# Two operands of the matmuls at other addresses: the turned rows 128 bytes on, the activation tiles 256 bytes on

## The edit

Two gaps of 32 float32 per partition (128 bytes) are declared, one ahead of `xT` and one ahead of `act`. `xT`, `h`, `tmp` and `gB` move on by 128 bytes, `act` by 256. The two tiles that share the place of `tmp` (`pair` and `tok_l`) are moved with it. The block of vectors (`vT`) is cut from 768 to 680 values, so everything behind it (`ident`, `ones`, `wsT`, `wr`, `wk`, `st` and others) begins 96 bytes earlier than before. `raw`, `whi`, `wlo`, `big`, and the two tiles of the experts that lie over `xT` (`more_raw`, `third`) stay.

```diff
--- before.py
+++ after.py
@@ -31,6 +31,8 @@
 RING = 4
 SLOTS = 6
 BANK = 512
+XT_GAP = 32
+ACT_GAP = 32
 ds = bass.ds
 
 
@@ -144,12 +146,14 @@
         raw = sb("raw", [P, RING, PANEL])
         whi = sb("whi", [P, 2, PANEL], F32R)
         wlo = sb("wlo", [P, 2, PANEL], F32R)
+        xT_gap = sb("xT_gap", [P, XT_GAP])
         xT = sb("xT", [P, KT * 2 * TM], F32R)
         h = sb("h", [P, TOK, D])
         tmp = sb("tmp", [P, TOK, D])
         gB = sb("gB", [P, D])
+        act_gap = sb("act_gap", [P, ACT_GAP])
         act = sb("act", [P, 2, 2, T], F32R)
-        vT = sb("vT", [P, 6, P])
+        vcol = sb("vT", [P, 5 * P + 3 * CT + KT])
         ident = sb("ident", [P, P])
         ones = sb("ones", [P, P])
         wsT = sb("wsT", [P, HEADS, P])
@@ -170,7 +174,7 @@
         more_raw = nc.alloc_sbuf_tensor_at("more_raw", [P, SLOTS - RING, PANEL], F32, offset=arena_at + 4 * (BIG + (RING + 2 + 2) * PANEL))
         third = nc.alloc_sbuf_tensor_at("third", [P, 2, PANEL], F32R, offset=arena_at + 4 * (BIG + (SLOTS + 2 + 2) * PANEL))
         row_scr = xT[:, (SLOTS - RING) * PANEL:(SLOTS - RING) * PANEL + TOK * D]
-        pair = nc.alloc_sbuf_tensor_at("pair", [P, 2, CT, T], F32R, offset=arena_at + 4 * (BIG + (RING + 4) * PANEL + KT * 2 * TM + TOK * D))
+        pair = nc.alloc_sbuf_tensor_at("pair", [P, 2, CT, T], F32R, offset=arena_at + 4 * (BIG + (RING + 4) * PANEL + KT * 2 * TM + TOK * D + XT_GAP))
         uext = big[:, 0:KT * EXT].rearrange("p (k c) -> p k c", k=KT)
         conv_at = KT * EXT + 32
         cv = big[:, conv_at:conv_at + KT * T].rearrange("p (k c) -> p k c", k=KT)
@@ -194,7 +198,7 @@
         moe_o = nc.alloc_sbuf_tensor_at("moe_o", [P, 2 * D], F32, offset=arena_at + 4 * 2 * KT * P)
         orow, gF = moe_o[:, 0:D], moe_o[:, D:2 * D]
         tH = nc.alloc_sbuf_tensor_at("tok_h", [P, TOK * D], F32R, offset=arena_at + 4 * 2 * KT * P)[:, :].rearrange("p (t d) -> p t d", t=TOK)
-        tL = nc.alloc_sbuf_tensor_at("tok_l", [P, TOK * D], F32R, offset=arena_at + 4 * (BIG + (RING + 4) * PANEL + KT * 2 * TM + TOK * D))[:, :].rearrange("p (t d) -> p t d", t=TOK)
+        tL = nc.alloc_sbuf_tensor_at("tok_l", [P, TOK * D], F32R, offset=arena_at + 4 * (BIG + (RING + 4) * PANEL + KT * 2 * TM + TOK * D + XT_GAP))[:, :].rearrange("p (t d) -> p t d", t=TOK)
         h_rows = nc.dram_tensor("h_rows", [T, D], F32, kind="Internal").ap()
         rowA, rowB = h[:, 0, :], h[:, 1, :]
         osq = [tmp[:, 1, 2 * DE:2 * DE + BANK], tmp[:, 1, 2 * DE + BANK:2 * DE + 2 * BANK], wk[:, BANK:2 * BANK], wk[:, 2 * BANK:3 * BANK]]
@@ -217,7 +221,6 @@
         V_DW = P
         V_CW2 = 5 * P
         V_FG2 = V_CW2 + 3 * CT
-        vcol = vT[:, :, :].rearrange("p r c -> p (r c)")
 
         diag = tmp[:, 0, 0:PE_LAST * P].rearrange("p (k c) -> p k c", c=P)
         sq_acc = tmp[:, 1, 3 * BANK:4 * BANK]
@@ -1502,7 +1505,7 @@
             v.wait_ge(root_ready, 1)
             V.reciprocal(st[:, RS + 1:RS + 2], st[:, RT + 1:RT + 2]).then_inc(scale_ready, 1)
             v.wait_ge(vec_turned, 1)
-            V.tensor_copy(vT[:, 0, :], ps[:, 5, 0:P]).then_inc(vec_ready, 1)
+            V.tensor_copy(vcol[:, 0:P], ps[:, 5, 0:P]).then_inc(vec_ready, 1)
             v.wait_ge(scale_ready, 3)
             scale_chunk(1, 0)
             scale_meta(2)
@@ -1521,8 +1524,8 @@
                 V.scalar_tensor_tensor(out=row_pair(k, 1), in0=turned_pair(k), scalar=vcol[:, V_PRE + k:V_PRE + k + 1],
                                        in1=row_pair(k, 0), op0=ALU.mult, op1=ALU.subtract).then_inc(xlo_ready, 1)
             v.wait_ge(vec_turned, 2)
-            V.tensor_copy(flat(vT[:, 1:5, :])[:, 0:TAPS * KT], ps[:, 2, 0:TAPS * KT])
-            V.tensor_copy(vT[:, 5, 0:3 * CT + KT], ps[:, 3, 0:3 * CT + KT]).then_inc(vec_ready, 1)
+            V.tensor_copy(vcol[:, V_DW:V_DW + TAPS * KT], ps[:, 2, 0:TAPS * KT])
+            V.tensor_copy(vcol[:, V_CW2:V_CW2 + 3 * CT + KT], ps[:, 3, 0:3 * CT + KT]).then_inc(vec_ready, 1)
 
             v.sem_inc(glu_done, 2)
             v.wait_ge(pad_ready, 1)
```

## The computation

```python
# first block
u = rms_norm(concat(meta, x), norm_mix_pre)
u = conformer_conv(u, ...)              # u @ w_in (2048 x 4096), gate, 31-tap depthwise conv,
                                        # layer norm, silu, @ w_out (2048 x 2048)
h = h + rms_norm(u, norm_mix_post)
u = swiglu(rms_norm(h, norm_ffn_pre), ffn_w_gate, ffn_w_up, ffn_w_down)   # 2048 x 5632, 5632 x 2048
h = h + rms_norm(u, norm_ffn_post)
# second block
proj = rms_norm_2(h, norm_mix_g) @ w_in                                   # 2048 x 9216
y_conv = short_conv_mixer(b_c, c_c, h_c, conv_w) @ w_up_conv
y_sgu = spatial_gating_mixer(z_s, ...) @ w_up_sgu
h = h + (g_conv * y_conv + g_sgu * y_sgu) @ w_out
h = h + hierarchical_moe(rms_norm_2(h, norm_ffn_g), ...)                  # 16 experts, 2 of a group for a row
return rms_norm_2(h, norm_final_g)
```

## Baseline

| what | before |
|---|---|
| time, median of 3 runs (lowest to highest) | 2221.39 us (2220.92 to 2221.42) |
| span of the profiled execution | 2219.5 us |
| TensorE busy (matmul, weight load) | 2201.7 us (99%), 1904.6 us (86%) |
| VectorE, ScalarE, GpSimd busy | 73%, 55%, 11% |
| granted TensorE clock | 9 tenths or more in all 40 slices |
| memory traffic | 235 GB/s over the span |

### One profiled run, no edit

How to read it: one execution, slowest core, us unless ns; L and a number is a source line. 1 busy time by engine, 2 the same in 40 slices (tenths; PEclk the granted TensorE clock), 3 DMA queues, 4 the chain that set the end, 5 groups by cost and what they waited for, 6 DMA issues and landing times.

```text
span 2219.5 us, 34337 instructions
## 1 busy us (share of the span) xinstructions
PE 2201.7 (99%) x11916; PEld 1904.6 (86%) x11916; DVE 1618.5 (73%) x1962; ACT 1212.5 (55%) x1249; POOL 245.4 (11%) x121
## 2 busy tenths in 40 slices
PE   9999999999999999999999999999999999999998
PEld 9999778888888888888888888888888888888886
DVE  6999886555555554445696665567569899999998
ACT  5456564444444443344553454444467778787886
POOL 5999000000000000000000010000020000101001
PEclk9999999999999999999999999999999999999999
DMA  8655448666666655555677676665559999999995
GB/s 232 195 170 173 171 152 227 189 189 189 189 189 188 188 183 197 189 190 191 188 201 197 171 194 188 188 186 189 190 210 367 380 359 376 382 372 392 369 378 239
DMA packets 446407, 516.41 MB, mean 233 GB/s; under 512 B 13003, under 2 KB 407923, under 8 KB 410355
## 3 DMA queue, kind: packets, MB, share of 16 engines
q1 hardware_dynamic: 443268, 502.21, 69.5%
q0 software_dynamic: 2800, 13.13, 1.5%
q10 hardware_dynamic: 272, 0.20, 0.0%
HBM read 514.45 MB, written 6.29 MB: 235 GB/s over the span
## 4 chain that ended last, share of the span: by engine, by line
PE 90%; DVE 5%; issue 2%; ACT 1%; DVEq 1%; POOL 0%; ACTq 0%; POOLq 0%
PE ps L2766 27%; PE ps L2644 16%; PE ps L2771 14%; PE ps L2999 10%; PE ps L3016 7%; PE ps L3004 5%; DVE ps L1567 3%; PE ps L2846 2%; PE ps L2657 1%; PE ps L2540 1%; PE ps L2445 1%; PE ps L2520 1%; PE ps L2521 1%; PE ps L2701 1%; DVEq L48 0%
## 5 line engine op out<-in xcount | busy, mean ns | idle before, releaser
L1444 DVE TENSOR_TENSOR wlo<-raw,whi 128x2048 fp32r<-128x2048 f32 x247 | 565.3, 2289 | 165.2 <-ACT whi L795 164.8
L795 ACT ACTIVATE whi<-raw 128x2048 fp32r<-128x2048 f32 x284 | 543.3, 1913 | 243.2 <-PE ps L2644 183.5
L2766 PE MATMUL ps<-xT,whi 128*128 128x512 f32 x2528 | 604.8, 391 | 0.1
L2766 PEld LDWEIGHTS ps<-xT,whi 128*128 128x128 f32 x2528 | 464.1, 188 | 89.8 <-issue 0.3
L2771 PEld LDWEIGHTS ps<-xT,wlo 128*128 128x128 f32 x2528 | 325.1, 191 | 13.5 <-DVE wlo L1444 0.6
L1105 ACT ACTIVATE wk<-ps 128x256 f32<-128x256 f32 x184 | 68.8, 383 | 479.6 <-PE ps L2771 479.4
L2771 PE MATMUL ps<-xT,wlo 128*128 128x256 f32 x2528 | 329.3, 283 | 0.2 <-DVE wlo L1444 0.2
L2644 PE MATMUL ps<-whi,act 128*128 128x512 f32 x1072 | 254.0, 389 | 0.0
L2644 PEld LDWEIGHTS ps<-whi,act 128*128 128x128 f32 x1072 | 201.1, 188 | 42.0 <-issue 0.3
L1458 DVE TENSOR_TENSOR wlo<-raw,whi 128x2048 fp32r<-128x2048 f32 x94 | 214.0, 2287 | 4.6 <-ACT whi L803 4.3
L1805 DVE TENSOR_TENSOR wk<-ps,wk 128x256 f32<-128x256 f32 x184 | 77.9, 423 | 154.5 <-ACT wk L1105 152.9
(11 more groups left out here) (410 smaller groups left out, 2681.0 us busy)
## 6 DMA issues: line engine op xcount, KB each, us to landing
raw<-in_w_in SPq DMA_DIRECT2D x72, 1024.0 KB, 5.5
raw<-in_w_exp_up SPq DMA_DIRECT2D x56, 1024.0 KB, 7.2
raw<-in_ffn_w_gate SPq DMA_DIRECT2D x44, 1024.0 KB, 5.6
raw<-in_ffn_w_up SPq DMA_DIRECT2D x44, 1024.0 KB, 5.6
raw<-in_ffn_w_down SPq DMA_DIRECT2D x44, 1024.0 KB, 4.7
raw<-in_w_exp_gate SPq DMA_DIRECT2D x40, 1024.0 KB, 6.5
raw<-in_conv_w_in SPq DMA_DIRECT2D x32, 1024.0 KB, 6.2
more_raw<-in_w_exp_down SPq DMA_DIRECT2D x32, 1024.0 KB, 7.8
```

Of the source, the lines that this page charges most:

```text
L795: fn(whi[:, s % 2, :], raw[:, s % RING, :], ACT.Copy).then_inc(hi_ready, 1)
L1444: V.tensor_tensor(wlo[:, s % 2, :], raw[:, s % RING, :], whi[:, s % 2, :], ALU.subtract).then_inc(lo_ready, 1)
L2766: mm(out_at, whi[:, s % 2, at:at + P], moving, start=(k == 0), stop=False)
```

## Timing with the edit

Change in run time: +0.43%.

The changed kernel is slower: 2230.66 us, median of 4 runs (2230.41 to 2231.18), against 2221.35 us, median of 4 runs (2220.92 to 2221.42). The ratio is 1.0043, with a 95% interval of 1.0031 to 1.0055. The span of the profiled execution is 2228.8 us, 9.3 us longer than before.

The account below looks back on a forecast made before the run. TensorE was taken to bound the kernel (90% of the chain of waits). Of up to 15 us in the feature panels, with row panels worth 2 to 3 us at most, 9 us was counted on: 2212 us, range 2198 to 2224.

Parts of the forecast that it names:

- any change of the pace from matmul to matmul goes straight into the time: Whole kernel: TensorE is 90% of the chain of waits; only time between matmuls can change, going straight into the end.
- the two reads: Feature panels: streamed turned rows and weights being loaded stand on the same place within 512 bytes and meet, costing 1 to 3 ns.
- the sign for the 512-column matmuls: Feature panels: 128 bytes would part the reads, saving up to 3 ns on 5,056 matmuls, 15 us; 9 us counted on.
- The 228 ns behind it: Feature panels: sixteen 512-column matmuls start in 3.65 us, 228 ns each.
- The other half of that step: First stage: rows stepping by 2176 bytes take 123 to 125 ns, against 126 ns from the line for 272 columns.
- 2 to 3 us of gain at most: Row panels: at 226 ns a matmul, already below 228, so worth 2 to 3 us at most.
- The prediction's rival on the other side: Feature panels: the rows' new place meets the weights' read where the old did not, 2231 us; slower by over 0.2%: 0.14.
- Its term of 2 ns on all 5,056 matmuls: Matmuls of L2766 and L2771: 2 ns more on each of the 5,056, giving 2231 us.
- every place that moved is an operand of those matmuls: Whole change: every place moved is an operand of the TensorE matmuls reading the turned rows and row panels.

## Review

### Why the prediction was wrong

The prediction said 2212 us, 9 us faster; the kernel became 9.3 us slower, 2230.66 us.

The main cause: the change put the turned rows 128 bytes (modulo 256) away from the panel blocks with which they meet in TensorE, where they had stood at a multiple of 512 bytes. At that distance a 512-column matmul of the feature panels (a block of the panel is loaded as weights, the turned rows stream past it) takes 232.8 ns from start to start instead of 228.6, and 2528 of them cost 10.6 us; the 256-column ones gave 2.2 us back, and the matmuls that load the turned rows as weights or stream the tile moved with them added 1.4 us. That it is the distance of the two operands of a matmul, not the place of either, was shown from three sides: with every tile up to the activation tiles moved by 128 bytes the kernel took 2221.3 us; with the turned rows 256 bytes on, 2221.27 us; and with the panels, the turned rows and the activation tiles all moved by 128 bytes the feature panels ran at 228.6 ns while the experts, whose panels had now moved against their weights, took over the cost (233 ns, 2232.47 us).

Point by point:

- That TensorE bounds the kernel, and that any change of the pace from matmul to matmul goes straight into the time, held: the busy time of the moved lines grew by 9.8 us and the span by 9.3 us.
- That the two reads, of the streamed operand and of the weights being loaded, have to do with each other by their places held for 512 columns: the pace follows the distance of the two, and it is nearly the same whether VectorE and ScalarE work at the time or not (232.2 to 233.7 ns after the change). By the Trainium skill (SBUF — State Buffer, section "SBUF: two separate sides"), TensorE and ScalarE never wait on anyone there, and on the side of the engines only the pair of ports shared by VectorE and GpSimd causes contention; a kernel for which that were the whole of it would have stayed at 2221 us. The trace agrees that ScalarE and VectorE do not matter: with the activation tiles alone moved by 128 bytes, the matmuls that load them take 232.2 to 232.6 ns in all four cases. It does not agree that this is the whole of it: these matmuls took 226.7 ns before the move. What inside the chip makes the two reads meet was argued, not shown.
- The step that failed is the sign for the 512-column matmuls: equal places of the two operands were held to cost 1 to 3 ns a matmul, which 128 bytes would save on all 5,056 matmuls of the feature panels. The 228 ns behind it is a mean of unlike steps: the first five of a group of 16 take 232.1 ns, the other ten 226.7, as in the row panels. At 128 bytes the first five are at 232.1 again and the ten at 233.2, so the move mended nothing and cost 6.5 ns on each of the ten. What makes the first five slow stays open.
- The other half of that step was the first stage, which was read as faster for its turning distance. For its 272 columns the sign has some ground: in its high panels the steps at 128 bytes are 1.2 to 1.7 ns shorter than those at 0, and the two swap with the change; the 256-column matmuls, too, became 0.8 ns shorter, 2.2 us in all. But its low panels show no such swap (even matmuls 125.4 ns before and 125.8 after, odd ones 121.9 and 121.0, though their distances changed places), and it could not show what 128 bytes does to 512 columns, where the sign is the other one. What sets the pace of the low panels stays open.
- The row panels (a block of the activation tiles is loaded, the panel streams past it) were given 2 to 3 us of gain at most, from being near their best. At 256 bytes they did not move at all (254.0 us before and after for the high ones). With the activation tiles alone at 128 bytes they lost 9.1 us, and the kernel took 2230.67 us. So the change was spared that second loss, since the two gaps ahead of the activation tiles add up to 256.
- The prediction's rival on the other side, that the new place meets the other read where the old one did not, 2231 us, was the right one for 512 columns; that its number is so close is in part luck. Its term of 2 ns on all 5,056 matmuls stands for two unlike ones, whose mean is 1.7: 4.2 ns more on the 512-column matmuls and 0.8 ns less on the 256-column ones. The 1.4 us of the other matmuls that read moved tiles are not in it.
- Not every place that moved is an operand of those matmuls, as the prediction had it: `h`, `tmp`, `gB` and the tiles behind the block of vectors moved too. They cost nothing, nor do the copies of that block, which are cut differently: the copies and the tiles 96 bytes earlier are in the kernel with the turned rows 256 bytes on, at 2221.27 us, and `h`, `tmp` and `gB` stand 128 bytes on in the kernel whose panels moved too, where the feature panels ran at 228.6 ns.

### What to carry to other kernels

Where TensorE is the bound and weight loads run under the stream (here they were busy 86% of the time), the places of the two operands within 256 bytes are part of the layout: here both on the same place was the fast layout for 512 columns, and 128 bytes apart cost 2% of a 512-column matmul. A small tile, a gap or a cut block ahead of an operand can shift it unseen; compare the time from start to start of the same matmul before and after, not the busy share, which stood at 99% in both. A guess from a stage with another shape says little on the sign: here 256 columns gained 0.8 ns where 512 lost 4.2. A mean over a group can hide that most of its steps already run at the good pace, so look at the steps by their place in the group. Shifting one operand alone, and then both, tells whether a place or a distance counts.

### What the runs showed of the hardware that was not expected

At a granted clock of 1.00 (2.4 GHz) most steps were 226 to 227 ns for 512 columns and 120 ns for 256: a difference of some 107 ns for 256 columns, and about 13 ns on top of each. At 128 bytes of distance nearly all steps were 228 to 241 ns for 512 columns, with means of 232.4 to 233.6 ns whichever operand had moved and whether it streamed or was loaded; in the feature panels this cost falls on ten of the 15 steps of a group (226.7 to 233.2 ns), while the first five are at 232.1 ns at either distance. The 256-column steps became a little shorter (118.7 ns) though more spread, and in the high panels of the first stage the 272-column steps were 1.2 to 1.7 ns shorter at 128 bytes than at 0. Distances of 0 and 256 bytes gave the same pace to 0.1 ns. As the weight blocks of a tile lie 512 bytes apart, the runs do not tell whether it is a matmul's own block or the next one that its stream meets. No other distance was tried by itself, so whether 32 or 64 bytes cost the same for 512 columns stays open.
